# Gated recurrence: six preparation steps of each head issued by GpSimd instead of VectorE

## The chip, the cores and the metric

The kernel runs on one core of one Trainium2 chip. A core has five engines with instruction streams of their own: TensorE (PE, matrix products, with weight loads listed as PEld), VectorE (DVE), ScalarE (ACT), GpSimd (POOL) and SyncE (SP, which here only issues DMAs). They meet through semaphores: an instruction raises a counter when it is done, and another engine waits until the counter has reached a number. All data that the engines work on lie in on-chip memory of 128 partitions (SBUF), and TensorE writes its results to PSUM, a second on-chip memory. The metric is the device time of one execution in microseconds (us); lower is better.

## The reference, cut to what matters

The program is a stack of two blocks over 1024 tokens. The stage in question belongs to the second block: a gated linear recurrence with 4 heads of 128 channels. In chunks of a sequence it computes, per head, with q the queries, f_raw the raw gate, v the values:

```python
f = lower_bound + (1.0 - lower_bound) * jax.nn.sigmoid(f_raw.astype(f32))
k = 1.0 - f
log_f = jnp.log(f)
...
def step(state, inp):
    qc, kc, vc, lfc = inp
    b = jnp.cumsum(lfc, axis=2)
    b_last = b[:, :, -1:, :]
    o_inter = jnp.einsum('bhck,bhkv->bhcv', qc * jnp.exp(b), state)
    rel = jnp.where(causal[:, :, None], b[:, :, :, None, :] - b[:, :, None, :, :], -jnp.inf)
    scores = jnp.einsum('bhik,bhjk,bhijk->bhij', qc, kc, jnp.exp(rel))
    o_intra = jnp.einsum('bhij,bhjv->bhiv', scores, vc)
    state = (jnp.exp(b_last[:, :, 0, :])[..., None] * state
             + jnp.einsum('bhck,bhcv->bhkv', kc * jnp.exp(b_last - b), vc))
    return state, o_inter + o_intra
```

With one layer the lower bound is 0, so f is the sigmoid of the raw gate. The kernel uses chunks of 128 tokens: the output of a chunk is a masked product of queries, keys and values inside the chunk, plus the queries decayed by exp(b) times the state that enters it; the state is updated with the keys times exp(b_last - b).

## The kernel before

Stages run one after the other, each with its own semaphores. The recurrence is `stage_hgrn`. It holds one head at a time in tiles of 128 channels by 1024 tokens, and goes through 4 heads of 8 chunks, 32 units in all.

*Levels.* So that no exponential overflows, the inside of a chunk is split into 7 levels of span L = 1, 2, 4, ..., 64 (`LEVELS`): at each level, tokens in the right half of a block of 2L look back at keys in its left half, with the decay taken against the block's middle. For each level two differences fill a slab of `lev`: for the left half, reference minus the log key (`ref` + `nb`), for the right half `b` minus `ref`. ScalarE turns the slab into exponentials, then VectorE multiplies the right half with the queries (`scaled`). TensorE multiplies each slab with itself (`scores`, L2800), adds the diagonal from `k` and `q` (L2801), VectorE applies the masks (L2766) and TensorE multiplies with the values (`output`, L2818), adding the decayed queries `qb` times the state `S` (L2822).

*Preparation of a head*, `prelude(h, s)`, in 8 steps, on VectorE and ScalarE: softplus and log gate (L2724, L2725), their cumulated sum `b` (L2729), the log keys `nb` (L2732), the differences of the 7 levels (L2709, L2710), the keys' exponents `ke` (last `b` of the chunk plus `nb`, L2743), the scaled queries (L2716), the decayed queries `qb` = q x exp(b) (L2754). The keys `ke` go through ScalarE's exponential, are turned by TensorE (L2787) and copied to `keT` by ScalarE (L2660), for the state updates (`update`, L2809).

*Order.* It is written out by hand. Head 0 is prepared alone. Then, for each unit (head h, chunk c), VectorE masks the scores, updates the state (L2772, L2775) and does step c of the preparation of head h + 1. TensorE does, per unit, the update, the scores of the next unit and the outputs of this one; in chunks 3 and 4 it also turns the keys of the next head. ScalarE follows the same steps. `lev`, `q`, `k`, `eb` and `qb` have two buffers, `b`, `nb` and `ke` one. GpSimd sets the pattern `reset` once and then only issues the stores of finished outputs, two per head.

The instructions that the prediction speaks of, besides these, are elementwise lines of the first block: L1468 and L1573 (an operand times a repeated column or row), L1473 (a mask added to rows), L1461 (a sum of two outputs), L1576 (a product of PSUM and one on-chip tile), L1211 and L1325 (products of two on-chip tiles).

## Time and profile before

| | us |
|---|---|
| median of 3 runs | 3303.75 |
| lowest to highest | 3302.42 to 3304.05 |
| the profiled execution | 3301.2 |
| its span, first to last instruction | 3299.4 |
| TensorE busy in the span | 2966.3 |
| VectorE busy | 1746.7 |
| ScalarE busy | 1262.6 |
| GpSimd busy | 302.3 |
| the recurrence, first load to last output | 1851.5 to 2021.6 |

The span is measured between instructions, the time around it adds 1.8 us. Shares over the whole span say little about this change, as it touches a stage of some 170 us; so the stage is read by itself, from the timelines of its engines. In a row of a timeline come the start in us, the duration, the engine, the line, the operation, the tile written and those read, the shape, and in brackets the idle time of the engine just before, with what ended it. Consecutive instructions of an engine overlap a little: the next starts before the recorded end of the last.

### The profile page before, as it was taken

What the parts mean: (1) busy time and instruction counts of PE and PEld (TensorE: products, weight loads), DVE (VectorE), ACT (ScalarE), POOL (GpSimd) and SP (SyncE); (2) the same over time, 40 slices, a digit from 0 to 9 for tenths busy, and PEclk for the clock granted to TensorE, in tenths of its full rate; (3) what the DMA queues carried; (4) which work ended last, traced back from release to release, by engine and by line L of the source; (5) the groups of instructions that cost most, each with busy time, mean ns of one, the idle gap of its engine ahead of it and who ended that gap; (6) DMA issues with size and microseconds to landing.
All of it is one profiled execution on the core that took longest, in us unless ns stands there. A gap on an engine that the chain in (4) does not pass through costs nothing. (4 is left out here: it accounts for less than half of the span.)

```text
span 3299.4 us, 46849 instructions
## 1 busy us (share of the span) xinstructions
PE 2966.3 (90%) x17182; PEld 2110.1 (64%) x17183; DVE 1746.7 (53%) x2670; ACT 1262.6 (38%) x2003; POOL 302.3 (9%) x447
## 2 busy tenths in 40 slices
PE   7999889779699999987999599668889999999998
PEld 5788667756333333326788597357657888887776
DVE  6221665562543042327744685765558777744554
ACT  5220223350444455544433343511335544534423
POOL 2000002410022222220000000000000000000000
PEclk9999989789799999998999799789999999999999
DMA  6332564833699699873333211101222222263432
GB/s 216 107 97 71 171 207 146 217 98 125 234 384 409 237 387 408 320 316 130 112 114 98 77 49 55 68 2 31 87 77 77 83 90 77 96 217 134 167 109 83
DMA packets 342844, 509.82 MB, mean 155 GB/s; under 512 B 46589, under 2 KB 239940, under 8 KB 339472
## 3 DMA queue, kind: packets, MB, share of 16 engines
q1 hardware_dynamic: 308576, 436.81, 38.2%
q0 software_dynamic: 16336, 44.15, 3.6%
q10 hardware_dynamic: 17760, 26.48, 2.3%
q8 instruction: 118, 1.93, 0.2%
q14 instruction: 54, 0.44, 0.0%
HBM read 431.42 MB, written 85.10 MB: 157 GB/s over the span
## 5 line engine op out<-in xcount | busy, mean ns | idle before, releaser
L2305 PE MATMUL exp_up_psum<-exp_w,exp_x 128*64 128x512 f32 x1536 | 345.2, 603 | 5.7 <-issue 5.1
L2305 PEld LDWEIGHTS exp_up_psum<-exp_w,exp_x 128*64 128x64 f32 x1536 | 107.4, 138 | 209.9 <-issue 208.8
L2228 DVE COPY exp_w<-hN 128x1024 f32<-128x1024 f32 x128 | 90.0, 703 | 261.8 <-PE exp_up_psum L2305 240.8
L2362 ACT ACTIVATE exp_w<-exp_w_raw_down 128x1024 f32 x188 | 185.2, 1055 | 37.7 <-DMA exp_w_raw_down<-in_expert_w_out 37.5
L2322 PE MATMUL exp_down_psum<-exp_w,exp_h_turned 128*64 128x512 f32 x768 | 177.8, 600 | 6.5 <-ACT exp_w L2362 6.5
L2228 DVE COPY exp_w<-exp_w_raw_up 128x1024 f32<-128x1024 f32 x128 | 90.3, 710 | 120.3 <-PE exp_up_psum L2305 108.8
L438 PE MATMUL in_ps_psum<-hN_hi,in_wh 128*128 128x512 f32 x336 | 134.9, 402 | 5.1 <-DVE hN_lo L827 5.0
L439 PE MATMUL in_ps_psum<-hN_lo,in_wh 128*128 128x512 f32 x336 | 132.8, 395 | 0.0
L440 PE MATMUL in_ps_psum<-hN_hi,in_wl 128*128 128x512 f32 x336 | 132.5, 394 | 0.0
L4117 DVE TENSOR_TENSOR up_wl<-up_w,up_wh 128x512 fp32r<-128x512 f32 x133 | 91.8, 691 | 72.9 <-ACT up_wh L3987 72.8
L4162 DVE TENSOR_TENSOR up_lo_B<-up_w,up_hi_B 128x512 fp32r<-128x512 f32 (+1 forms) x66 | 57.4, 870 | 122.9 <-ACT up_hi_B L4034 122.9
L3681 DVE TENSOR_TENSOR in_wl<-in_w,in_wh 128x512 fp32r<-128x512 f32 x91 | 62.6, 691 | 105.1 <-ACT in_wh L3605 105.1
L438 PE MATMUL wout_ps_psum<-mixF_hi,wout_wh 128*128 128x512 f32 x256 | 106.2, 415 | 11.9 <-DVE mixF_lo L1802 10.6
L2322 PEld LDWEIGHTS exp_down_psum<-exp_w,exp_h_turned 128*64 128x64 f32 x768 | 49.8, 136 | 100.4 <-issue 87.4
L430 DVE CAST in_wh<-in_w 128x1024 fp32r<-128x1024 f32 x21 | 14.6, 694 | 184.1 <-PE in_ps_psum L440 184.1
L3987 ACT ACTIVATE up_wh<-up_w 128x512 fp32r<-128x512 f32 x133 | 83.3, 627 | 70.2 <-PE up_z_psum L3931 32.6
L3931 PE MATMUL up_x_psum<-up_hi_T,up_wh 128*128 128x512 f32 x264 | 103.3, 391 | 2.0 <-DVE up_wl L4117 1.3
L3931 PE MATMUL up_x_psum<-up_hi_T,up_wl 128*128 128x512 f32 x264 | 102.8, 390 | 0.0
L3931 PE MATMUL up_x_psum<-up_lo_T,up_wh 128*128 128x512 f32 x264 | 102.8, 389 | 0.0
L440 PE MATMUL wout_ps_psum<-mixF_hi,wout_wl 128*128 128x512 f32 x256 | 102.3, 400 | 0.0
L439 PE MATMUL wout_ps_psum<-mixF_lo,wout_wh 128*128 128x512 f32 x256 | 102.2, 399 | 0.0
L4034 ACT ACTIVATE up_hi_B<-up_w 128x512 fp32r<-128x512 f32 (+1 forms) x66 | 51.0, 772 | 131.1 <-PE up_z_psum L440 106.2
(852 smaller groups left out, 7551.2 us busy)
## 6 DMA issues: line engine op xcount, KB each, us to landing
exp_w_raw_up<-in_expert_w_in SPq DMA_DIRECT2D x128, 512.0 KB, 15.8
exp_w_raw_down<-in_expert_w_out SPq DMA_DIRECT2D x128, 512.0 KB, 15.4
hN<-in_expert_w_in SPq DMA_DIRECT2D x128, 512.0 KB, 15.4
in_w<-in_w_in SPq DMA_DIRECT2D x50, 512.0 KB, 4.0
up_w<-in_ffn_up SPq DMA_DIRECT2D x88, 256.0 KB, 3.3
up_w<-in_ffn_down SPq DMA_DIRECT2D x22, 512.0 KB, 3.5
up_down_a<-ffn_act SPq DMA_DIRECT2D x44, 256.0 KB, 3.4
up_w<-in_ffn_down SPq DMA_DIRECT2D x44, 256.0 KB, 2.6
```

The source lines that it names most:

```text
L438: pe.matmul(out, r(w[0]), r(x[0]), start=start, stop=False)
L439: pe.matmul(out, r(w[0]), r(x[1]), start=False, stop=False)
L440: return pe.matmul(out, r(w[1]), r(x[0]), start=False, stop=stop)
L2228: dve.tensor_copy(w[:, c, :], raw[u][c]).then_inc(s_have[c], 1)
L2305: mm = pe.matmul(pu[lanes(j), :, :], xt[:, c % (KT // 2), lanes(c // (KT // 2))], f[:, :, j * FH:(j + 1) * FH], start=c == 0, stop=c == KT ...
L2322: mm = pe.matmul(py[lanes(j), :], ht[:, k % (KE // 2), lanes(k // (KE // 2))], w[:, c, j * HALF:(j + 1) * HALF], start=k == 0, stop=k == K ...
L2362: act.activation(w[:, KT + k, :], K.exp_down[:, bass.ds(r + k, 1), :].rearrange("p o n -> p (o n)"), ACT.Copy).then_inc(s_down[k], 1)
L3681: dve.tensor_tensor(wl[i % R][:].bitcast(F32R), stationary[op](n), wh[i % R][:], ALU.subtract).then_inc(s_al, 1)
L3931: mm = pe.matmul(out, r32(w[r][:, k, :]), r32(v[o][:, k, :]), start=opens and k == 0 and x == 0, stop=k == 3 and x == 2, skip_group_check= ...
L3987: act.activation(wh[i % R][:].bitcast(F32R), stationary[op](n), ACT.Copy).then_inc(s_ah, 1)
L4117: dve.tensor_tensor(wl[i % R][:].bitcast(F32R), stationary[op](n), wh[i % R][:], ALU.subtract).then_inc(s_al, 1)
L4162: dve.tensor_tensor(d_wl[r][:, 0:n].bitcast(F32R), d_w[r][:, 0:n], d_wh[r][:, 0:n], ALU.subtract).then_inc(s_dwl, 1)
```

## The change

Three parts of the preparation leave VectorE's list for GpSimd's: the keys' exponents `ke`, the differences of the two widest levels (L = 32 and 64, the slabs 5 and 6), and the decayed queries `qb`. The operations and tiles are the same, 128x1024 for `ke` and `qb`, two of 128x512 for each level. GpSimd runs them as one list per head, as soon as the log keys are there; the list for head h + 1 stands ahead of the stores of head h. The differences by GpSimd count on a semaphore of their own (`s_pd`, `ND` = 5 levels stay on `s_d`), ScalarE's `level` waits on the one or the other, VectorE waits for GpSimd's reads before it overwrites `b`, and ScalarE waits for `qb` before it overwrites `eb`.

```diff
--- before.py
+++ after.py
@@ -2607,6 +2607,7 @@
         s_z, s_ls, s_nlk, s_lf, s_b, s_nb, s_d, s_kd, s_qm, s_qb, s_k, s_e, s_eb, s_ke, s_kt, s_ktc, s_lv, s_m, s_su, s_S, s_o, s_oc = (
             K.sem(f"hg_{n}") for n in ("zero", "log1p", "neg_logk", "logf", "b", "logk_b", "diff", "ke_log", "q_scaled", "qb", "k", "exp", "e_cum",
                                        "ke", "turned", "keT", "scores", "masked", "update", "S", "o", "o_copied"))
+        s_pd, ND = K.sem("hg_pool_diff"), NL - 2
         span = lambda t, L: t.rearrange("p (n h l) -> p n h l", h=2, l=L)
         chunks = lambda t: t.rearrange("p (c t) -> p c t", t=P)
         masks = K.const[:, K.const_at["pair1"][0]:K.const_at["pair1"][0] + NS * P].rearrange("p (l t) -> p l t", l=NS)
@@ -2630,7 +2631,33 @@
                 pool.memset(reset[:], 1.0).then_inc(s_z, 1)
                 pool.wait_ge(s_z, 1)
                 pool.memset(chunks(reset[:])[:, :, 0:1], 0.0).then_inc(s_z, 1)
+
+                def diffs(h, n):
+                    L = LEVELS[n]
+                    bs, ns, d = span(b[:], L), span(nb[:], L), span(lev[h % 2][:, n, :], L)
+                    ref = bs[:, :, 0, L - 1:L].to_broadcast([P, T // (2 * L), L])
+                    pool.tensor_tensor(d[:, :, 0, :], ref, ns[:, :, 0, :], ALU.add).then_inc(s_pd, 1)
+                    pool.tensor_tensor(d[:, :, 1, :], bs[:, :, 1, :], ref, ALU.subtract).then_inc(s_pd, 1)
+
+                def prelude(h):
+                    pool.wait_ge(s_nb, h + 1)
+                    if h:
+                        pool.wait_ge(s_kt, 2 * h)
+                    last = chunks(b[:])[:, :, P - 1:P].to_broadcast([P, NC, P])
+                    pool.tensor_tensor(chunks(ke[:]), last, chunks(nb[:]), ALU.add).then_inc(s_kd, 1)
+                    if h >= 2:
+                        pool.wait_ge(s_lv, NC * (h - 1))
+                    for n in range(ND, NL):
+                        diffs(h, n)
+                    pool.wait_ge(s_qv[h % 2], 32 * (h // 2 + 1))
+                    pool.wait_ge(s_eb, h + 1)
+                    if h >= 2:
+                        pool.wait_ge(s_o, NC * (h - 1))
+                    pool.tensor_tensor(qb[h % 2][:], q[h % 2][:], eb[h % 2][:], ALU.mult).then_inc(s_qb, 1)
+                prelude(0)
                 for h in range(H):
+                    if h + 1 < H:
+                        prelude(h + 1)
                     for n in U:
                         pool.wait_ge(s_oc, 2 * h + n + 1)
                         pool.dma_start(out[h * P:(h + 1) * P, n * BANK:(n + 1) * BANK], od[n][:]).then_inc(s_st[n], 16)
@@ -2650,7 +2677,10 @@
                     step.mark(act.activation(le[:], le[:], ACT.Ln, bias=1.0))
 
                 def level(h, n):
-                    act.wait_ge(s_d, 2 * (NL * h + n + 1))
+                    if n < ND:
+                        act.wait_ge(s_d, 2 * (ND * h + n + 1))
+                    else:
+                        act.wait_ge(s_pd, 2 * ((NL - ND) * h + n - ND + 1))
                     act.activation(lev[h % 2][:, n, :], lev[h % 2][:, n, :], ACT.Exp).then_inc(s_e, 1)
 
                 def keys_turned(h, n):
@@ -2668,6 +2698,7 @@
                         act.wait_ge(s_b, h + 1)
                         if h >= 2:
                             act.wait_ge(s_S, nS(NC * (h - 1)))
+                            act.wait_ge(s_qb, h - 1)
                         act.activation(eb[h % 2][:], b[:], ACT.Exp).then_inc(s_eb, 1)
                         level(h, 0)
                         level(h, 1)
@@ -2725,6 +2756,8 @@
                         dve.scalar_tensor_tensor(x[w][:], x[w][:], 0.0, le[:], ALU.min, ALU.subtract).then_inc(s_lf, 1)
                         if h:
                             dve.wait_ge(s_eb, h)
+                            dve.wait_ge(s_kd, h)
+                            dve.wait_ge(s_pd, 2 * (NL - ND) * h)
                         dve.wait_ge(s_lf, h + 1)
                         dve.tensor_tensor_scan(b[:], reset[:], x[w][:], 0.0, ALU.mult, ALU.add).then_inc(s_b, 1)
                     elif s == 1:
@@ -2737,21 +2770,13 @@
                         diffs(h, 1)
                     elif s == 2:
                         diffs(h, 2)
-                        if h:
-                            dve.wait_ge(s_kt, 2 * h)
-                        last = chunks(b[:])[:, :, P - 1:P].to_broadcast([P, NC, P])
-                        dve.tensor_tensor(chunks(ke[:]), last, chunks(nb[:]), ALU.add).then_inc(s_kd, 1)
                     elif s < NL:
-                        diffs(h, s)
+                        if s < ND:
+                            diffs(h, s)
                         if s == 3:
                             dve.wait_ge(s_qv[w], 32 * (h // 2 + 1))
                             scaled(h, 0)
                         scaled(h, s - 2)
-                        if s == 5:
-                            dve.wait_ge(s_eb, h + 1)
-                            if h >= 2:
-                                dve.wait_ge(s_o, NC * (h - 1))
-                            dve.tensor_tensor(qb[w][:], q[w][:], eb[w][:], ALU.mult).then_inc(s_qb, 1)
                     else:
                         scaled(h, s - 2)
                         scaled(h, s - 1)
```

VectorE in head 0, from the log keys of head 1 in chunk 1 to the masking of chunk 3, before (`hg_levels1` is the slab set of head 1, the last number of a shape is the span):

```order
L2732 SCALAR_TENSOR_TENSOR hg_logk_b<-hg_neg_logk,hg_b 128x1024
L2709 TENSOR_TENSOR hg_levels1<-hg_b,hg_logk_b 128x512
L2710 TENSOR_TENSOR hg_levels1<-hg_b 128x512
L2709 TENSOR_TENSOR hg_levels1<-hg_b,hg_logk_b 128x256x2
L2710 TENSOR_TENSOR hg_levels1<-hg_b 128x256x2
L2766 TENSOR_TENSOR hg_att0<-hg_att0_psum,const 128x1024
L2775 SCALAR_TENSOR_TENSOR hg_S0<-hg_S1,hg_e_cum0,hg_su_psum 128x128
L2709 TENSOR_TENSOR hg_levels1<-hg_b,hg_logk_b 128x128x4
L2710 TENSOR_TENSOR hg_levels1<-hg_b 128x128x4
L2743 TENSOR_TENSOR hg_ke<-hg_b,hg_logk_b 128x1024
L2766 TENSOR_TENSOR hg_att1<-hg_att1_psum,const 128x1024
L2775 SCALAR_TENSOR_TENSOR hg_S1<-hg_S0,hg_e_cum0,hg_su_psum 128x128
```

and with the change:

```order
L2765 SCALAR_TENSOR_TENSOR hg_logk_b<-hg_neg_logk,hg_b 128x1024
L2740 TENSOR_TENSOR hg_levels1<-hg_b,hg_logk_b 128x512
L2741 TENSOR_TENSOR hg_levels1<-hg_b 128x512
L2740 TENSOR_TENSOR hg_levels1<-hg_b,hg_logk_b 128x256x2
L2741 TENSOR_TENSOR hg_levels1<-hg_b 128x256x2
L2791 TENSOR_TENSOR hg_att0<-hg_att0_psum,const 128x1024
L2800 SCALAR_TENSOR_TENSOR hg_S0<-hg_S1,hg_e_cum0,hg_su_psum 128x128
L2740 TENSOR_TENSOR hg_levels1<-hg_b,hg_logk_b 128x128x4
L2741 TENSOR_TENSOR hg_levels1<-hg_b 128x128x4
L2791 TENSOR_TENSOR hg_att1<-hg_att1_psum,const 128x1024
L2800 SCALAR_TENSOR_TENSOR hg_S1<-hg_S0,hg_e_cum0,hg_su_psum 128x128
```

The keys' exponents between the differences of level 2 and the masking of chunk 3 (`hg_att1`) are gone; the rows down to the masking of chunk 2 (`hg_att0`) are the same.

GpSimd from the start of the stage (`hg_reset` is the pattern that restarts the cumulated sum in each chunk), before:

```order
L2628 UNCONDITIONAL_BRANCH
L2630 MEMSET hg_reset 128x1024
L2632 MEMSET hg_reset 128x8
L2636 DMA hgrn_o<-hg_o0 128x512
L2636 DMA hgrn_o<-hg_o1 128x512
```

and with the change, in the part for head 1, which follows the same six rows for head 0:

```order
L2647 TENSOR_TENSOR hg_ke<-hg_b,hg_logk_b 128x1024
L2639 TENSOR_TENSOR hg_levels1<-hg_b,hg_logk_b 128x16x32
L2640 TENSOR_TENSOR hg_levels1<-hg_b 128x16x32
L2639 TENSOR_TENSOR hg_levels1<-hg_b,hg_logk_b 128x8x64
L2640 TENSOR_TENSOR hg_levels1<-hg_b 128x8x64
L2656 TENSOR_TENSOR hg_qb1<-hg_q1,hg_e_cum1 128x1024
L2663 DMA hgrn_o<-hg_o0 128x512
L2663 DMA hgrn_o<-hg_o1 128x512
```

Six elementwise instructions of head 1 now stand between the pattern and the first stores.

## Rows read from the trace of the kernel before

**Rows 1.** Busy time by stretch: us, PE, PEld, DVE, ACT, POOL, granted clock, DMA.
```profile
1859.00:1880.00 21.00, 2.20 (x8) 1.43 (x8) 20.82 (x27) 12.25 (x13) 0.00 (x0) 0.50 0.21 67
...
1919.40:1955.10 35.70, 33.37 (x294) 32.84 (x293) 31.66 (x42) 15.69 (x17) 1.08 (x2) 1.00 0.18 62
...
1990.80:2021.00 30.20, 30.11 (x270) 29.92 (x268) 12.08 (x15) 0.65 (x2) 0.54 (x1) 1.00 0.05 19
```

**Rows 2.** Timeline of VectorE, head 0 (start us, us, line, operation, idle before).
```profile
1863.80 1.22 DVE L2732 SCALAR_TENSOR_TENSOR hg_logk_b<-hg_neg_logk,hg_b 128x1024 f32<-128x1024 f32 x1
...
1874.63 0.69 DVE L2710 TENSOR_TENSOR hg_levels<-hg_b 128x512 f32<-128x512 f32 x1
...
1878.17 1.90 DVE L2716 TENSOR_TENSOR hg_levels<-hg_levels,hg_q 128x512 f32<-128x512 f32 x3
```

**Rows 3.** Timeline of VectorE, head 1 with the preparation of head 2.
```profile
1927.00 1.22 DVE L2732 SCALAR_TENSOR_TENSOR hg_logk_b<-hg_neg_logk,hg_b 128x1024 f32<-128x1024 f32 x1
1928.32 0.69 DVE L2709 TENSOR_TENSOR hg_levels<-hg_b,hg_logk_b 128x512 f32<-128x512 f32 x1
...
1930.73 1.22 DVE L2766 TENSOR_TENSOR hg_att<-hg_att_psum,const 128x1024 f32<-128x1024 f32 x1
...
1933.33 1.22 DVE L2743 TENSOR_TENSOR hg_ke<-hg_b,hg_logk_b 128x1024 f32<-128x1024 f32 x1
1934.46 1.22 DVE L2766 TENSOR_TENSOR hg_att<-hg_att_psum,const 128x1024 f32<-128x1024 f32 x1
...
1945.62 1.22 DVE L2754 TENSOR_TENSOR hg_qb<-hg_q,hg_e_cum 128x1024 f32<-128x1024 f32 x1
```

**Rows 4.** Timeline of TensorE, outputs of chunks 1, 2 and 3 of head 1.
```profile
1926.88 2.05 PE L2818 MATMUL hg_o_psum<-hg_att,hg_iT 128*128 128x128 f32 x16 [1.48 <-DVE hg_att L2766]
...
1932.01 2.05 PE L2818 MATMUL hg_o_psum<-hg_att,hg_iT 128*128 128x128 f32 x16 [0.84 <-DVE hg_att L2766]
...
1936.13 1.95 PE L2818 MATMUL hg_o_psum<-hg_att,hg_iT 128*128 128x128 f32 x16
```

**Rows 5.** GpSimd's elementwise lines: count, ns min/median/max, first and last start, form.
```profile
L1473 POOL TENSOR_TENSOR ml_u_rows<-ml_u_rows,const x16: 1263/1268/1373, 597.4 to 666.7; 128x512 f32<-128x512 f32 x16
...
L1468 POOL TENSOR_TENSOR ml_kw<-ml_kT,ml_cols x20: 1037/1039/1317, 583.8 to 665.7; 128x512 f32<-128x512 f32 x20
...
L1211 POOL TENSOR_TENSOR gla_ka<-gla_k,gla_e_inv x16: 722/728/1180, 497.4 to 569.3; 128x256 f32<-128x256 f32 x16
```

**Rows 6.** Timeline in the first block: L1573 alone, then beside a GpSimd add.
```profile
606.85 0.69 DVE L1573 SCALAR_TENSOR_TENSOR ml_qw<-mixF,ml_w_rows 128x512 f32<-128x512 f32 x1 [4.05 <-DMA ml_w_rows<-ml_rows]
...
636.47 1.27 POOL L1473 TENSOR_TENSOR ml_u_rows<-ml_u_rows,const 128x512 f32<-128x512 f32 x1
...
636.91 1.38 DVE L1573 SCALAR_TENSOR_TENSOR ml_qw<-mixF,ml_w_rows 128x512 f32<-128x512 f32 x1
```

**Rows 7.** Timeline, 23 us later: both engines with instructions waiting.
```profile
659.19 1.26 POOL L1473 TENSOR_TENSOR ml_u_rows<-ml_u_rows,const 128x512 f32<-128x512 f32 x1
...
659.62 1.38 DVE L1573 SCALAR_TENSOR_TENSOR ml_qw<-mixF,ml_w_rows 128x512 f32<-128x512 f32 x1
...
660.41 1.72 POOL L1461 TENSOR_TENSOR ml_o<-ml_o 128x512 f32<-128x512 f32 x1
660.92 0.68 DVE L1576 SCALAR_TENSOR_TENSOR ml_probs<-ml_qk_psum,ml_exp_pair 128x512 f32<-128x512 f32 x1
```

**Rows 8.** Timeline earlier in the first block: GpSimd waiting beside two multiplies.
```profile
497.37 1.18 POOL L1211 TENSOR_TENSOR gla_ka<-gla_k,gla_e_inv 128x256 f32<-128x256 f32 x1
...
497.61 0.35 DVE L1325 TENSOR_TENSOR gla_qa<-gla_q,gla_e_mid 64x256 f32<-64x256 f32 x1
...
498.00 0.83 DVE L1325 TENSOR_TENSOR gla_qa<-gla_q,gla_e_mid 64x256 f32<-64x256 f32 x1
```

**Rows 9.** Busy time by stretch in the first block, columns as in the first group.
```profile
624.00:630.00 6.00, 3.56 (x32) 3.40 (x32) 2.94 (x10) 2.30 (x8) 3.16 (x3) 1.00 0.97 237
630.00:634.00 4.00, 4.00 (x22) 4.00 (x23) 2.45 (x9) 2.29 (x8) 0.30 (x1) 0.58 0.40 117
```

## Prediction

> **What bounds the kernel now.** The change touches one stage, the gated recurrence of the second block. I read first the busy time by stretch, then the timelines of VectorE and TensorE for one head, then other stages in which GpSimd and VectorE work at once. [rows 1] separates three regimes. In 1859 to 1880 the preparation of head 0 stands alone: VectorE is busy 20.82 of 21.0 us and everybody waits for it. In 1919.4 to 1955.1, one whole head (chunks of head 1, preparation of head 2), TensorE is busy 33.37 of 35.70 us, VectorE 31.66. In 1990.8 to 2021, the last head, which has nothing to prepare beside it, TensorE is busy 30.11 of 30.20.
>
> Where do TensorE's 2.33 free us of a middle head lie? Almost all in two waits for VectorE's masked scores: 1.48 us ahead of the outputs of chunk 1 and 0.84 ahead of those of chunk 2; ahead of chunk 3 there is none, nor later [rows 4]. 1.48 + 0.84 = 2.32. So from the output of chunk 2 on, TensorE sets the pace of the head. Now compare where the moved work stands [rows 3]: the keys' exponents at 1933.33, after the masking of chunk 2 (1930.73), the decayed queries at 1945.62, the two widest levels near them. All of it comes after the point from which VectorE is no longer late. Taking it from VectorE gains nothing in heads 1 to 3; it can gain only in the preparation of head 0.
>
> **What is removed.** Per head on VectorE: the keys' exponents and the decayed queries, 1.22 us each and 1.13 from start to start (1933.33 to 1934.46 [rows 3]), and four differences of 0.69, started 0.60 apart. 2 x 1.13 + 4 x 0.60 = 4.67 us. For head 0 that is the ceiling of the gain (20.82 of 21.0 are VectorE's); for heads 1 to 3 it is 0.
>
> **What is added.** The same six instructions on GpSimd, issued in one run as soon as the log keys (L2732) are there. Their own time: an ordinary add of 128x512 takes 1.27 us there, 128x256 takes 0.73, and one whose second operand is repeated along the innermost axis 1.04 at 128x512 [rows 5]. A plain 128x1024 is then 1.27 + 2 x (1.27 - 0.73) = 2.35, the repeated kind 1.90 if its fixed part is the plain one's 0.18 (2 x 1.04 - 0.18). The keys' exponents and all four differences have such a repeated operand, the decayed queries have not. Low: 1.90 + 4 x 1.04 + 2.35 = 8.4 us per head; high, all plain: 2.35 + 4 x 1.27 + 2.35 = 9.8. I take the low end, since L1468 is the nearest row; the short rows of 32 and 64 elements keep the high end open.
>
> Here a page speaks for the high end. The Trainium skill, "GPSIMD Engine Reference", section 2.1 Instruction dispatch, says that a body with two inputs gets at most one operand per cycle, some 2.5 cycles an element, which makes no difference for a repeated operand. The row of 1.04 us against 1.27 speaks against it. By the page the sum below would be its upper end.
>
> **What they do to each other.** This decides the case. Alone, VectorE's L1573, which reads two operands from on-chip memory, takes 0.69 us; with a GpSimd add in flight from 636.47 it took 1.38 and ended 0.55 us after that add's end (638.29 against 637.74) [rows 6]. The other way round, a GpSimd add that found L1573 at work took 1.72 instead of 1.27, ending 1.13 after it (662.13 against 661.00) [rows 7]. So they run one after the other. L1576, which reads PSUM and one other operand, keeps its 0.68 inside that same add [rows 7]. Of VectorE's work in our stage the differences, the scaled queries, the log keys and the scan read two on-chip operands; only the masking and the state updates read PSUM. VectorE's differences thus cannot lie beside GpSimd's.
>
> Who comes next when both have a queue? At 659.62 VectorE had been waiting, GpSimd's following add was issued at 660.41, and VectorE got in between [rows 7]. At 497.37 GpSimd was waiting, and got in between two multiplies of VectorE, the second of which stretched from 0.35 to 0.83 [rows 8]. I take turns: one of each.
>
> *A middle head*, in us after the log keys' end (1927.00 + 1.22 = 1928.22 [rows 3]). VectorE's first difference ends at 0.79. Then in turn, a GpSimd instruction adding its time less 0.14 (1.27 - 1.13), a difference 0.55: exponents 2.55, difference 3.10, wide difference 4.00, 4.55, 5.45, 6.00. The masking of chunk 2 starts here, at 5.9 in place of 2.5 (1930.73). Beside it two wide differences run, to 6.90 and 7.90; VectorE's next difference ends at 8.45, the decayed queries at 10.66, its last before chunk 3 at 11.21. Masking of chunk 3 starts at 11.2 instead of 6.24 (1934.46): 4.95 late. TensorE began the outputs of chunk 3 at 1936.13, 0.45 after that masking ended (1934.46 + 1.22), so TensorE is 4.95 - 0.45 = 4.5 us late, and from there on it has no slack to win it back. At the plain rate the same walk ends at 12.57: 5.9 late. The lighter VectorE queue of chunks 5 to 7 gives nothing back, since TensorE bounds them. Three middle heads: 13.5 to 17.6 us.
>
> *Head 0.* The log keys end at 1865.02, the last scaled queries at 1880.07, 15.05 later; 4.75 of these lie after level 4's last difference (1874.63 + 0.69) [rows 2]. With turns, and VectorE never on PSUM: first difference 0.73, exponents 2.49, 3.04, 3.94, 4.49, 5.39, 5.94, 6.84, 7.39, 8.29, 8.84, decayed queries 11.05, 11.60; then VectorE alone, one difference, two scaled levels and the two differences of level 4, 5 x 0.60: 14.6. ScalarE's three remaining exponentials with their two copies follow as now; I take the same 4.75: 19.35, which is 4.3 later (5.7 at the plain rate). The decayed queries in the middle of this run cost 2.2 us, though only chunk 1 wants them.
>
> *TensorE's clock.* In a middle head TensorE now waits 1.5 us, works 4.3, waits some 4.2 (0.84 + 3.4). In another stage, after 6.0 us of which it was busy 3.56, the granted clock of the next 4.0 us was 0.58, between the full 2.4 GHz and the half [rows 9]. One such fall per head would cost 4.0 x 0.42 = 1.7 us, three 5.0. Between 0 and 5.0 I take the middle, 2.5: our wait is the longer one, but it may not come at each head.
>
> Nothing for the rest: the new waits of VectorE (for GpSimd's reads of the old cumulated decays) and of ScalarE (for the decayed queries two heads back) are met half a head earlier; the stores on GpSimd's queue stand behind its run, which ends some 11 us after the log keys, before chunk 4's outputs are copied, and the store semaphore is asked for a head later.
>
> **Sum.** 4.3 + 13.5 + 2.5 = 20.3 us; bounds 17.8 (no clock fall) and 5.7 + 17.6 + 5.0 = 28.3. The profiled execution took 3301.2 us around its span of 3299.4, and the median of the three runs is 3303.75, so I add to the median: 3324, from 3321.6 to 3332.
>
> **Rivals.** *VectorE keeps its place* while it has work ready, and GpSimd slips in only under masking or a wait. For it: VectorE's instructions start 0.60 apart at 0.69 each, so there may be no gap to slip into, and in [rows 8] the second multiply came 0.04 after the first's end. Then the exponents run beside the masking of chunk 2, chunk 3 is masked no later than now, and the middle heads cost 0. In head 0 VectorE goes to its scaled level 3 (7.85), stops there for an exponential that ScalarE has queued behind the keys', and lets GpSimd in: exponents to 9.7, two exponentials to 11.8, and so on to about 16.5, 1.5 late. 3305.3, no change. This is the case that ends on the other side, and it decides if GpSimd's first exponents wait until the masking.
>
> *No exclusion* for these operands: head 0 gains what ScalarE's exponentials leave of 4.67, some 4 us, the middle heads 0: 3299.8, within 0.2%; even the ceiling of 4.67 gives 3299.1. Against it stand both stretched rows. The Trainium skill, "SBUF — State Buffer", section Who interferes with whom, says that a VectorE instruction with two SBUF inputs and a GpSimd instruction that reads SBUF exclude each other. By that page this rival would have no chance at all; the trace agrees for its multiplies and adds.
>
> *GpSimd keeps its place*, all six in a row: VectorE's second difference waits until 0.79 + 8.05 = 8.85, chunk 2 is masked at 10.6 instead of 2.5, each middle head loses 8.1 and head 0 some 4: 28, so 3332. Against it: [rows 7].
>
> **How the numbers follow.** A measurement of this kernel can tell about 0.2% (6.6 us) from no change. Turns 0.70, VectorE first 0.15, GpSimd first 0.09, no exclusion 0.06 (0.02 of it for a gain beyond the bound that I don't see). Faster 0.02, same 0.15 + 0.04 = 0.19, slower 0.79. The forecast and the case of GpSimd first hold 0.79, a little under 8 in 10, so the range reaches down to VectorE first: 3305 to 3334.
>
> **What would show it.** Right: GpSimd's six instructions of a head recorded at 1.4 to 2.8 us where they met VectorE; VectorE's first differences of a head at 1.3 to 2.4 instead of 0.69; TensorE's wait ahead of chunk 2's outputs grown from 0.84 to about 4.2 us; a middle head of 40 to 42 us instead of 35.7; the last head still 30.2; the stage 18 to 24 us longer, all else as before. Wrong: differences at 0.69 throughout with GpSimd's exponents stretched until a masking (VectorE first), or both unstretched (no exclusion). A head that grows with TensorE busy and its granted clock under 1.0 would put the loss on the clock, not on the turns.

## The result and the profile after

| | before | after |
|---|---|---|
| median of 5 runs | 3304.05 | 3324.78 |
| lowest to highest | 3302.42 to 3308.01 | 3320.89 to 3327.38 |
| the profiled execution | 3301.2 | 3325.39 |
| its span | 3299.4 | 3323.6 |
| the recurrence, first load to the next stage's first load | 170.50 | 191.64 |

The ratio of the times is 1.006, with a 95% interval of 1.0049 to 1.0072: the kernel is 0.6% slower, some 20.7 us by the medians; 3324.0 had been predicted. The stage alone grew by 21.14 us. The rest of the difference between the two spans lies in stages that the change does not touch: 1.65 us ahead of the recurrence, 1.41 behind it.

Line numbers have moved: VectorE's differences stand at L2740 and L2741 now, the scaled queries at L2747, the log keys at L2765, the masking at L2791; GpSimd's keys' exponents at L2647, its differences at L2639 and L2640, its decayed queries at L2656; TensorE's outputs at L2843.

Busy time by stretch, the columns of [rows 1]: preparation of head 0, two heads with a preparation beside them, and the last head.

```profile
1861.00:1882.00 21.00, 1.12 (x4) 0.72 (x4) 20.90 (x17) 7.71 (x8) 11.05 (x6) 0.50 0.19 60
1890.38:1930.87 40.49, 34.74 (x294) 34.36 (x293) 33.37 (x36) 15.46 (x17) 11.81 (x8) 0.96 0.04 11
1930.87:1972.50 41.63, 34.92 (x294) 34.53 (x293) 33.59 (x37) 15.58 (x17) 11.23 (x8) 0.92 0.15 54
2013.81:2043.80 29.99, 29.89 (x268) 29.69 (x266) 12.07 (x15) 0.66 (x2) 0.54 (x1) 1.00 0.05 19
```

A middle head grew from 35.7 to 41.6 us. VectorE lost instructions (x42 to x37) and is still busy 33.59 us where it was 31.66 [rows 1]: it is recorded as busy while it stands. The last head, with no preparation beside it, is as before.

VectorE in the preparation of head 0, in answer to [rows 2]:

```profile
1865.62 1.22 DVE L2765 SCALAR_TENSOR_TENSOR hg_logk_b<-hg_neg_logk,hg_b 128x1024 f32<-128x1024 f32 x1
1866.88 0.69 DVE L2740 TENSOR_TENSOR hg_levels<-hg_b,hg_logk_b 128x512 f32<-128x512 f32 x1
1867.49 2.40 DVE L2741 TENSOR_TENSOR hg_levels<-hg_b 128x512 f32<-128x512 f32 x1
...
1875.69 2.84 DVE L2740 TENSOR_TENSOR hg_levels<-hg_b,hg_logk_b 128x512 f32<-128x512 f32 x1
...
1884.10 0.69 DVE L2747 TENSOR_TENSOR hg_levels<-hg_levels,hg_q 128x512 f32<-128x512 f32 x1 [0.74 <-ACT hg_levels L2684]
1885.96 0.69 DVE L2747 TENSOR_TENSOR hg_levels<-hg_levels,hg_q 128x512 f32<-128x512 f32 x1 [1.17 <-ACT hg_levels L2684]
```

VectorE and GpSimd in the preparation of head 2, beside head 1, in answer to [rows 3]:

```profile
1939.58 1.91 POOL L2647 TENSOR_TENSOR hg_ke<-hg_b,hg_logk_b 128x1024 f32<-128x1024 f32 x1 [9.01 <-DVE hg_logk_b L2765]
1939.59 2.44 DVE L2740 TENSOR_TENSOR hg_levels<-hg_b,hg_logk_b 128x512 f32<-128x512 f32 x1
1941.45 1.52 POOL L2639 TENSOR_TENSOR hg_levels<-hg_b,hg_logk_b 128x512 f32<-128x512 f32 x1
1941.95 1.56 DVE L2741 TENSOR_TENSOR hg_levels<-hg_b 128x512 f32<-128x512 f32 x1
...
1946.38 1.21 DVE L2791 TENSOR_TENSOR hg_att<-hg_att_psum,const 128x1024 f32<-128x1024 f32 x1
...
1947.33 2.35 POOL L2656 TENSOR_TENSOR hg_qb<-hg_q,hg_e_cum 128x1024 f32<-128x1024 f32 x1
...
1947.77 2.47 DVE L2740 TENSOR_TENSOR hg_levels<-hg_b,hg_logk_b 128x512 f32<-128x512 f32 x1
...
1950.76 1.21 DVE L2791 TENSOR_TENSOR hg_att<-hg_att_psum,const 128x1024 f32<-128x1024 f32 x1
```

Both engines record an instruction from its start to its end, the standing included. A difference that takes 0.69 us alone ends 0.55 us after the GpSimd step beside it; the next GpSimd step takes 1.5 instead of 1.07 and ends after that difference, and so on in turn. The masking at 1946.38, which reads PSUM, keeps its 1.21. It began 6.89 us after the log keys' end (2.5 before), the one at 1950.76 11.27 (6.24 before).

TensorE's outputs of chunk 2 in heads 0, 1 and 2, and of chunk 3 in head 1, in answer to [rows 4]:

```profile
1906.18 3.01 PE L2843 MATMUL hg_o_psum<-hg_att,hg_iT 128*128 128x128 f32 x16 [4.24 <-DVE hg_att L2791]
...
1947.64 3.78 PE L2843 MATMUL hg_o_psum<-hg_att,hg_iT 128*128 128x128 f32 x16 [5.20 <-DVE hg_att L2791]
...
1953.56 1.95 PE L2843 MATMUL hg_o_psum<-hg_att,hg_iT 128*128 128x128 f32 x16
...
1989.27 3.53 PE L2843 MATMUL hg_o_psum<-hg_att,hg_iT 128*128 128x128 f32 x16 [5.20 <-DVE hg_att L2791]
```

The wait of 0.84 us (0.77 in head 0) has become 4.24 in head 0 and twice 5.20. The sixteen products behind it take 3.0 to 3.8 us instead of 2.05, and the granted clock of the heads is 0.92 to 0.96: part of them ran at the lower level.

### The profile page after: what moved, and what is told of

Same layout as the page of the kernel before. It is cut to its first block and busy times, and to the rows that moved or that the text cites. A ratio compares the mean times of both kernels' runs of the same rounds, so it can differ in the third digit from the quotient of the medians.

```text
span 3323.6 us, 46857 instructions
## 1 busy us (share of the span) xinstructions
PE 2974.7 (90%) x17182; PEld 2116.5 (64%) x17183; DVE 1754.5 (53%) x2646; ACT 1261.6 (38%) x2003; POOL 343.7 (10%) x471
## 5 line engine op out<-in xcount | busy, mean ns | idle before, releaser
L438 PE MATMUL wout_ps_psum<-mixF_hi,wout_wh 128*128 128x512 f32 x256 | 105.1, 411 | 13.5 <-DVE mixF_lo L1802 12.2
L430 DVE CAST in_wh<-in_w 128x1024 fp32r<-128x1024 f32 x21 | 14.6, 693 | 184.1 <-PE in_ps_psum L440 184.1
```

The lines of the kernel that those rows point to most:

```text
L438: pe.matmul(out, r(w[0]), r(x[0]), start=start, stop=False)
```

## The experiments

The theory was that VectorE's steps with two operands from on-chip memory and GpSimd's steps take turns, and that a turn costs time where the masking of chunk 2 or 3 stands behind it. The rivals: the results that GpSimd makes are late for ScalarE and TensorE; any work of GpSimd costs; TensorE's clock is the cause. All numbers in us; the stage is measured from its first load to the next stage's first load, head 0's preparation from VectorE's first softplus to its first masking, a head from its first masking to that of the next. These three come from the one profiled execution of each kernel. The ratio is against runs of the kernel before on the same chip.

| kernel | stage | preparing head 0 | heads 0, 1, 2 | ratio |
|---|---|---|---|---|
| before | 170.50 | 24.93 | 35.62, 35.70, 35.70 | |
| after | 191.64 | 29.47 | 40.49, 41.63, 41.31 | 1.006 |
| spare_adds | 195.06 | 31.69 | 41.85, 41.92, 41.46 | 1.0078 [1.0061, 1.0095] |
| spare_sets | 170.61 | 24.93 | 35.63, 35.70, 35.70 | 1.0011 [1.0001, 1.0021] |
| spare_copies | 192.42 | 29.97 | 40.88, 41.40, 41.19 | 1.0067 [1.005, 1.0083] |
| only_ke | 179.46 | 25.50 | 38.91, 38.89, 37.38 | 1.0038 [1.0026, 1.0049] |
| only_wide | 185.22 | 26.95 | 38.11, 40.61, 40.61 | 1.0053 [1.0033, 1.0073] |
| only_qb | 177.41 | 25.89 | 37.63, 37.72, 37.72 | 1.0025 [1.0015, 1.0036] |
| filler | 190.43 | 29.70 | 40.52, 40.59, 40.60 | 1.0048 [1.0032, 1.0064] |
| wide_filler | 181.26 | 26.95 | 38.12, 39.07, 39.08 | 1.0024 [1.0013, 1.0035] |
| late | 178.76 | 28.92 | 36.88, 36.96, 36.95 | 1.004 [1.0026, 1.0054] |
| late_qb | 171.43 | 25.94 | 35.70, 35.77, 35.79 | 1.0005 [0.9993, 1.0016] |
| spread | 164.20 | 23.78 | 34.56, 33.66, 33.65 | 0.9981 [0.9972, 0.999] |

The whole program's time also carries differences of the other stages of a few us from run to run, so the readings go by the stage.

### What excludes what: spare_adds, spare_sets, spare_copies

Each is the kernel before, and GpSimd gets a list per head that nobody waits for, of adds, of memsets or of copies:

```diff
+pool.wait_ge(s_nb, h + 1)
...
+pool.tensor_tensor(o, last[:, 0:n].to_broadcast([P, n, P]), chunks(reset[:])[:, 0:n], ALU.add)
...
+pool.memset(spare[:, i % 2, :], 1.0)
...
+pool.tensor_copy(spare[:, i % 2, :], reset[:])
```

> The kernel before with all its work left on VectorE, and in each head, from the log keys on, six GpSimd adds of the shapes of the moved steps (five with a repeated operand, 128x1024 and four of 128x512, and a plain one of 128x1024) of the constant pattern into a spare tile that nobody reads. Theory of turns on the two-operand reads: these adds cost as the moved steps did though nothing waits for them. VectorE's first differences of a head take 1.4 to 2.4 us again, the middle heads grow from 35.7 to 41 to 43 us (the turns 5.6 each, the clock 1.2), head 0 by 7.6, as VectorE keeps its 4.67 us of work; the stage 28 us longer, 3332 in all. Rival, that the loss comes from GpSimd's results being late (ScalarE and TensorE waiting for slower steps): 0, so 3304 and heads of 35.7.

> The kernel before, and in each head, from the log keys on, eight GpSimd memsets of 128x1024 of a spare tile, some 7.6 us of GpSimd's time as the moved steps would take alone, that read nothing. Theory of turns on reads: nothing is read, so VectorE's differences stay at 0.69 us, the middle heads at 35.7, the total at 3304. Rival, that any GpSimd work beside VectorE costs (writes or issue included): as the spare adds, some 5 us a head and 3325 to 3332.

> The kernel before, and in each head, from the log keys on, six GpSimd copies of 128x1024 of the constant pattern to a spare tile: one operand is read. The prediction spoke of operations with two operands from on-chip memory on both sides. If both sides need two, VectorE's differences stay at 0.69 us and the stage at 170.5, 3304. If any read of GpSimd excludes VectorE's two-operand steps, VectorE's first differences take as long as one copy more, and the middle heads grow by about 0.8 of six copies' time less TensorE's present reach of 2 us, some 3 to 6 us each: 3318 to 3330.

Timelines of head 1, first of the spare adds, where VectorE's first two differences stand beside them:

```profile
1943.26 7.67 POOL L2645 TENSOR_TENSOR hg_spare<-hg_reset 128x1024 f32<-128x1024 f32 x5 [8.98 <-DVE hg_logk_b L2751]
...
1943.28 2.42 DVE L2728 TENSOR_TENSOR hg_levels<-hg_b,hg_logk_b 128x512 f32<-128x512 f32 x1
1945.62 1.52 DVE L2729 TENSOR_TENSOR hg_levels<-hg_b 128x512 f32<-128x512 f32 x1
```

of the spare memsets:

```profile
1930.03 7.20 POOL L2643 MEMSET hg_spare<- 128x1024 f32 x8 [8.96 <-DVE hg_logk_b L2747]
...
1930.08 0.69 DVE L2724 TENSOR_TENSOR hg_levels<-hg_b,hg_logk_b 128x512 f32<-128x512 f32 x1
```

and of the spare copies:

```profile
1941.11 1.54 DVE L2724 TENSOR_TENSOR hg_levels<-hg_b,hg_logk_b 128x512 f32<-128x512 f32 x1
...
1946.90 1.21 DVE L2781 TENSOR_TENSOR hg_att<-hg_att_psum,const 128x1024 f32<-128x1024 f32 x1
```

with all 24 copies in one row of the view by line (ns, shortest, median and longest, first and last start):

```profile
L2643 POOL COPY hg_spare<-hg_reset x24: 1031/1492/1561, 1867.7 to 1989.2; 128x1024 f32<-128x1024 f32 x24
```

Nothing depends on the spare adds, and the stage is 24.6 us longer (28 were expected): lateness of GpSimd's results is not needed for the loss. They read another tile than VectorE does, so it is not a dispute over one tile either. Eight memsets, 7.20 us in a row, leave VectorE's 0.69 and the stage as they were, so it is neither the presence of GpSimd's work nor its writes. The copies, which read one operand, cost 21.9: here the prediction's words were too narrow. On GpSimd's side one operand read from on-chip memory is enough; on VectorE's side it takes two, since the masking beside the copies keeps 1.21. The Trainium skill, "SBUF — State Buffer", section Who interferes with whom, draws the line just there: a VectorE instruction with two SBUF inputs contends with a GpSimd instruction that reads SBUF, not with one that only writes it. These three runs agree on both sides of the line.

### One step at a time: only_ke, only_wide, only_qb

Each is the kernel before with one of the three moves (the waits around them left out here); first the keys' exponents, then the two widest levels, then the decayed queries:

```diff
+                    pool.tensor_tensor(chunks(ke[:]), last, chunks(nb[:]), ALU.add).then_inc(s_kd, 1)
...
-                        dve.tensor_tensor(chunks(ke[:]), last, chunks(nb[:]), ALU.add).then_inc(s_kd, 1)
```

```diff
+                    for n in range(ND, NL):
+                        diffs(h, n)
...
-                        diffs(h, s)
+                        if s < ND:
+                            diffs(h, s)
```

```diff
+                    pool.tensor_tensor(qb[h % 2][:], q[h % 2][:], eb[h % 2][:], ALU.mult).then_inc(s_qb, 1)
...
-                            dve.tensor_tensor(qb[w][:], q[w][:], eb[w][:], ALU.mult).then_inc(s_qb, 1)
```

> The kernel before with only the keys' exponents moved to GpSimd. Theory of turns: two steps of VectorE ahead of the masking of chunk 2 or 3 meet the one long GpSimd step; a middle head grows by 1.75 us (the step's 1.8 on the shared reads stands ahead of the masking of chunk 2, the 1.13 that VectorE no longer does stand behind it), head 0 by 0.6; the stage by 5.9 us. If the loss were the long list as such (queueing on GpSimd), one step would cost next to nothing and the stage would be 170.5 to 171.

> The kernel before with only the differences of the two widest levels moved to GpSimd, started as soon as the log keys are there. Theory of turns: four GpSimd steps of 0.9 us on the shared reads stand ahead of the masking of chunk 2, which comes late by 3.6 of which TensorE's reach covers none; what VectorE gets rid of lies behind chunk 3. A middle head grows by 2.6 us, head 0 by 1.2, the stage by 9.0.

> The kernel before with only the decayed queries moved to GpSimd, started as soon as the log keys are there. Theory of turns: one GpSimd step of 2.2 us on the shared reads ahead of the masking of chunk 2, the 1.13 it spares VectorE lie behind chunk 3. A middle head grows by 2.2 us, head 0 by 1.1, the stage by 7.7. By dependence alone nothing could be lost, since the decayed queries are wanted a head later: 170.5.

Keys' exponents alone, the heads 0, 1 and 2 by stretch:

```profile
1886.62:1925.53 38.91, 35.77 (x294) 35.30 (x294) 32.42 (x41) 15.58 (x17) 3.59 (x3) 0.93 0.05 12
1925.53:1964.42 38.89, 34.79 (x294) 34.32 (x293) 32.46 (x41) 15.57 (x17) 3.00 (x3) 0.96 0.17 54
1964.42:2001.80 37.38, 33.28 (x294) 32.81 (x293) 32.46 (x41) 12.63 (x14) 3.00 (x3) 1.00 0.12 40
```

and TensorE's timeline, outputs of chunk 2 in heads 1 and 2:

```profile
1939.68 3.57 PE L2827 MATMUL hg_o_psum<-hg_att,hg_iT 128*128 128x128 f32 x16 [2.59 <-DVE hg_att L2775]
...
1978.58 2.05 PE L2827 MATMUL hg_o_psum<-hg_att,hg_iT 128*128 128x128 f32 x16 [2.58 <-DVE hg_att L2775]
```

Each part alone makes the stage longer, by 8.96, 14.72 and 6.91 us. For the keys' exponents the turns are right to 0.1 where the clock stayed up: head 2 is 1.68 longer (1.75 expected), head 0's preparation 0.57 (0.6). Heads 0 and 1 cost 3.3 and 3.2, as the clock fell in them: 38.89 - 37.38 = 1.5 us for a fall, after a wait of the same length (2.59 and 2.58). The decayed queries cost 2.0 in each head (2.2 expected) at a clock of 1.0 throughout. The two widest levels came out right in head 0 only, 2.49 longer (2.6 expected); heads 1 and 2 are 4.9 longer at a clock of 0.96, so that the stage lost 14.72 where 9.0 were expected, and the next section takes that apart. The three losses add up to 30.6, more than the 21.1 of all together; probably the waits and the falls of the clock partly cover one another there, which was not measured by itself.

### The clock by itself: filler, wide_filler

TensorE computes products whose result nobody reads, ahead of its wait for the masked scores of chunk 2; filler is built on the changed kernel, wide_filler on only_wide, with 14 products:

```diff
+                    if c == 2 and h + 1 < H:
+                        for n in range(16):
+                            pe.matmul(pt[:, 0, :], K.c("ident"), K.c("ident"), start=True, stop=True)
                     pe.wait_ge(s_m, u + 1)
```

> The changed kernel with sixteen products of 128x128 by TensorE, whose result nobody reads, ahead of its wait for the masked scores of chunk 2, in heads 0 to 2. If TensorE's clock fell after that wait because it had stood idle there, the granted clock of the three heads goes back from 0.92 to 0.96 to 1.0, the outputs of chunk 2 take 2.05 us again instead of 3.0 to 3.8, the stage gets 3.4 us shorter than with the change (191.6 to 188.2) and the heads some 40.0; the rest of the loss, 17.8, stays, as VectorE is as late as with the change. If the clock had nothing to do with it: 191.6 and heads of 40.5 to 41.6.

> The kernel with only the differences of the two widest levels on GpSimd, and fourteen products of 128x128, whose result nobody reads, by TensorE ahead of its wait for the masked scores of chunk 2 in heads 0 to 2. With the two widest levels alone, the head without a fall of the clock took 38.1 us and the two with one (granted 0.96) 40.6. Theory of turns with the clock apart: all three heads now take 38.0 to 38.3 us (2.4 to 2.6 more than the 35.7 before, the turns alone), the stage some 180.3 instead of 185.2. If the 40.6 came from the turns being taken in another order in those heads: 40.6 stays in two of them.

With filler, head 1 by stretch:

```profile
1927.85:1968.44 40.59, 37.15 (x326) 36.42 (x325) 33.42 (x37) 15.35 (x17) 11.24 (x8) 1.00 0.16 53
```

and TensorE's timeline there, the outputs of chunk 2 and the second turn of the keys in chunk 4:

```profile
1944.63 2.05 PE L2846 MATMUL hg_o_psum<-hg_att,hg_iT 128*128 128x128 f32 x16 [1.64 <-DVE hg_att L2791]
...
1955.93 0.63 PE L2812 MATMUL hg_turn_psum<-const,hg_ke 128*128 128x128 f32 x4 [0.19 <-ACT hg_keT L2690]
```

The clock is back at 1.00 and the outputs at 2.05, so the clock fell because TensorE stood idle in that wait. But the three heads became only 1.72 us shorter together (123.43 to 121.71), not 3.4, and the stage 1.21, as its loading and head 0's preparation, where no filler stands, took 0.5 longer. I had taken the 3.4 from the distance between VectorE's masking of chunk 3 and TensorE's outputs of chunk 3; with the clock up, TensorE comes to that masking earlier and waits there, and again for ScalarE at the second turn of the keys. In head 0 the fall cost nothing at all (40.49 and 40.52). What remains is the price of the turns without the clock: 40.5 - 35.6 and 40.6 - 35.7, 4.9 us a head.

wide_filler confirms the 1.5 us for a fall (40.61 to 39.07) and missed on the rest: two heads stay at 39.07, not 38.1, and the stage at 181.26. The rows put it down to who goes first. Beside head 0 VectorE's first difference starts at 1897.53 and takes 0.69, GpSimd's first step starts at 1897.57; beside head 1 GpSimd's starts at 1935.69, VectorE's at 1935.71, and VectorE's takes 1.60: it stands for one GpSimd step more, and the masking of chunk 2 begins 6.04 after the log keys instead of 5.08. Head 2 is as head 1. VectorE's later start there (0.10 after the log keys instead of 0.04) may come from the wait for the slabs' old contents, which its difference has from the preparation of head 2 on only; no run shows that.

### The place: late, late_qb

The list is held back: in late (keys' exponents on VectorE, the rest on GpSimd) until chunk 3 has been masked, in late_qb (decayed queries alone on GpSimd) until chunk 5 has.

```diff
                     pool.wait_ge(s_nb, h + 1)
+                    if h:
+                        pool.wait_ge(s_m, NC * (h - 1) + 4)
```

(with 6 in the place of 4 in late_qb).

> The changed kernel, but the keys' exponents are back on VectorE, and GpSimd's list of heads 1 to 3 (two widest levels and decayed queries) starts only when chunk 3 of the head before has been masked, from where TensorE is not waiting for VectorE any more. Theory (the loss is made ahead of the masking of chunks 2 and 3, and is hidden later): the middle heads return to 35.7 to 36.2 us, TensorE's wait ahead of chunk 2's outputs to 0.84; head 0, where nothing is late, costs 2.3 more than before; 3306. Rival (the exclusion costs wherever it falls): two thirds of the loss stay, some 3 us a head, 3314 to 3318.

> The kernel with only the decayed queries on GpSimd, but in heads 1 to 3 started when chunk 5 of the head before has been masked, where VectorE's queue is light, and not when the log keys are there. Theory (an exclusion costs only what is late for TensorE): the same step of 2.35 to 2.9 us of GpSimd, stretching one of VectorE's differences or scaled queries by some 2.2 us all the same, costs nothing in the heads, which go back from 37.7 to 35.7 us; head 0 keeps its 1.0, the stage 171.5 instead of 177.4, some 3304.5 in all. If a stretched VectorE step costs wherever it falls, as part of it did with the later list of the two widest levels, by ScalarE: 36.2 to 37.7 a head.

With late, the start of GpSimd's list beside head 1, a difference of level 4 beside the list, ScalarE's first copy of the turned keys, and TensorE's second turn:

```profile
1936.72 0.69 DVE L2738 TENSOR_TENSOR hg_levels<-hg_b,hg_logk_b 128x512 f32<-128x512 f32 x1
1937.01 3.14 POOL L2639 TENSOR_TENSOR hg_levels<-hg_b,hg_logk_b 128x512 f32<-128x512 f32 x1 [16.86 <-issue]
1937.32 0.69 DVE L2739 TENSOR_TENSOR hg_levels<-hg_b 128x512 f32<-128x512 f32 x1
1937.92 1.29 DVE L2745 TENSOR_TENSOR hg_levels<-hg_levels,hg_q 128x512 f32<-128x512 f32 x2
1939.13 1.22 DVE L2792 TENSOR_TENSOR hg_att<-hg_att_psum,const 128x1024 f32<-128x1024 f32 x1
...
1941.66 1.54 DVE L2739 TENSOR_TENSOR hg_levels<-hg_b 128x512 f32<-128x512 f32 x1
...
1944.20 0.58 ACT L2688 ACTIVATE hg_keT<-hg_turn_psum 128x512 f32<-128x512 f32 x1
...
1944.92 0.63 PE L2813 MATMUL hg_turn_psum<-const,hg_ke 128*128 128x128 f32 x4 [1.29 <-ACT hg_keT L2688]
```

With late_qb, the decayed queries, the difference that meets them, and the outputs of chunk 2:

```profile
1934.50 2.05 PE L2829 MATMUL hg_o_psum<-hg_att,hg_iT 128*128 128x128 f32 x16 [0.84 <-DVE hg_att L2777]
...
1945.31 2.35 POOL L2643 TENSOR_TENSOR hg_qb<-hg_q,hg_e_cum 128x1024 f32<-128x1024 f32 x1 [23.50 <-PE hg_o_psum L2833]
...
1946.31 1.90 DVE L2724 TENSOR_TENSOR hg_levels<-hg_b,hg_logk_b 128x512 f32<-128x512 f32 x1
```

late_qb came out as the theory has it: the collision is still there (1.90 instead of 0.68), TensorE is back at its 0.84, the heads at 35.7 to 35.8, the stage at 171.43. late did so in part. The wait ahead of chunk 2 is gone, but the heads keep 1.26 us where 0 to 0.5 were expected, and the stage 8.26: the stretched differences of level 4 hold up ScalarE's exponential, behind it in ScalarE's order stands the copy of the turned keys, and TensorE's second turn waits for that copy, 1.29. Head 0's preparation costs 4.0 where 2.3 were expected; I had counted all that VectorE is spared as a gain, but at the end of that preparation VectorE waits for ScalarE anyway (0.74 and 1.17).

The start of late's list shows something else: turns are not taken at every meeting. GpSimd's first step stood while VectorE ran two differences and two scaled queries one after the other, none of them stretched, and ended 0.94 us after the last of these, under the masking; its row takes 3.14 us beside head 1, 3.45 beside head 0 and 3.46 beside head 2. Behind that masking both engines take turns again. This is the order that the prediction called VectorE keeping its place. In the runs where the list starts with the log keys GpSimd got in after one difference or ahead of it; why it did not here, no run shows.

### The other way: spread

Everything stays on VectorE; the steps are dealt out again, so that little stands ahead of the maskings of chunks 1 and 2: the decayed queries and four scaled levels end up behind chunk 7, and ScalarE's list follows.

```diff
+                    elif s == 1:
                         dve.tensor_tensor_scan(b[:], reset[:], x[w][:], 0.0, ALU.mult, ALU.add).then_inc(s_b, 1)
-                    elif s == 1:
                         dve.scalar_tensor_tensor(nb[:], nlk[:], -1.0, b[:], ALU.mult, ALU.subtract).then_inc(s_nb, 1)
+                    elif s == 2:
                         diffs(h, 0)
                         diffs(h, 1)
-                    elif s == 2:
+                    elif s == 3:
                         diffs(h, 2)
...
-                    if c in (3, 4) and h + 1 < H:
-                        turn(h + 1, c - 3)
+                    if c in (4, 5) and h + 1 < H:
+                        turn(h + 1, c - 4)
```

> All elementwise work stays on VectorE, and GpSimd gets none; the steps of the preparation stand later in its list, so that the maskings of chunks 1 and 2 have less ahead of them: the scan moves from behind chunk 0 to behind chunk 1, the differences begin behind chunk 2, the turns of the keys stand behind chunks 4 and 5. If TensorE's 2.32 us of waits in a middle head are due to what VectorE has ahead of those two maskings, and all later work fits under TensorE, they go: middle heads of 33.4 to 34.5 us instead of 35.7, the stage 5 to 7 us shorter than 170.5, some 3297 in all, 0.2% under the kernel before. If the work that was pushed back is late for the next head instead, the heads stay at 35.7 or grow, and TensorE waits at its keys' turns or at the first scores of the next head.

Head 1 by stretch:

```profile
1916.60:1950.26 33.66, 33.30 (x294) 32.81 (x293) 31.59 (x42) 15.47 (x17) 1.13 (x3) 1.00 0.19 65
```

and its outputs of chunks 1 and 2 in TensorE's timeline:

```profile
1922.21 1.95 PE L2824 MATMUL hg_o_psum<-hg_att,hg_iT 128*128 128x128 f32 x16
...
1926.33 2.05 PE L2824 MATMUL hg_o_psum<-hg_att,hg_iT 128*128 128x128 f32 x16
```

Neither output has a wait any more. A middle head takes 33.66 us, of which TensorE is busy 33.30; the stage is 6.3 us shorter than before, and the kernel took 3296.7 (11 runs) against 3303.55 (18 runs): it beats both kernels, by 0.2% the one before.

## Why the prediction was right, and where it missed

*No gain in heads 1 to 3.* Shown from two sides: late_qb, which takes 1.13 us from VectorE behind chunk 5 and costs TensorE nothing, leaves 35.7 to 35.8; spread, which moves work from ahead of the two waits to behind them, takes away 2.04 of the 2.32 us. That each moved step alone brought no head below 35.7 says less, as each also cost turns.

*Prices on GpSimd.* Predicted at the low end, 1.90 for the keys' exponents, 1.04 for a difference, 2.35 for the decayed queries; where a step did not stand it took 1.91, 1.05 to 1.07 and 2.35, some 8.5 a head. The high end of 9.8, with every step at the plain rate, did not come out. The prediction had read that end out of the rate for two inputs in the Trainium skill's "GPSIMD Engine Reference", section 2.1 Instruction dispatch.

*Turns.* The walk had the maskings of chunks 2 and 3 at 5.9 and 11.2 us after the log keys. Measured: 5.92 and 11.16 beside head 0, 6.89 and 11.27 beside heads 1 and 2. So the alternation held, but its first step, VectorE first, held in two preparations of four. That changes TensorE's wait (5.20, predicted 4.2); with the clock up it does not change the length of the head, since chunk 3 decides (filler, 40.52 against 40.59 and 40.60). With the clock free it may: the fall cost nothing in head 0, where VectorE went first, and 1.04 and 0.71 in the heads 1 and 2. The choice of turns rested on two places in another stage, and it was partly luck that this list met VectorE so: in late VectorE kept its place for four instructions in a row.

*A middle head, 4.5.* This term was too small: it was 4.9 without the clock, 14.7 for three where 13.5 stood in the sum. The walk ended at the outputs of chunk 3; most of what it left out comes after them, at the second turn of the keys, which waits for ScalarE's copy (0.19 in filler's row; with filler the turn starts 0.57 us behind the product ahead of it, in the kernel before 0.28).

*The clock, 2.5 from 0 to 5.0.* The term was too large: 1.72 by filler (123.43 - 121.71). The price of a fall was near (1.7 estimated, 1.5 measured in two kernels), the clock fell in all three heads, and in head 0 the following waits swallowed it. The two misses, +1.2 and -0.8, nearly cancel: 16.41 for the three heads against 16.0.

*Head 0, 4.3.* Measured 4.54. VectorE's last difference of level 4 ended 14.70 after the log keys (14.6 predicted); from there to the end of the last scaled queries it took 5.11, not the same 4.75. Before, VectorE's own steps filled this stretch; now it waits in it for ScalarE's exponentials (0.74 and 1.17 in the last rows of head 0 above). By the prediction's count that is 4.76 later; 0.21 of it came back ahead of the first masking, whose wait went from 3.94 to 3.73.

*The rest*, the waits of VectorE and ScalarE for GpSimd and the stores: the last head shows nothing of them, and the spans differ no more behind the stage (1.41) than ahead of it (1.65). Of the rivals, VectorE first, no exclusion and GpSimd in a row are all excluded for this kernel by the rows of head 1; that the clock alone made the loss is excluded by filler.

## What to carry to other kernels

An engine that is not busy is no free place for work: ask whether its instructions and those of the engine that you relieve can run at once, and look in the trace for two such instructions that overlap. Read from the waits of the pacing engine which work stands ahead of them; moving work behind these waits on the same engine gained 6.3 us here, moving work to another engine lost 21. A wait that grows on TensorE can cost a second time by its clock, but what the clock takes is real only as far as no later wait would have taken it anyway.

## What the runs showed of the hardware that was not expected

- A GpSimd copy with a single operand from on-chip memory excludes VectorE's two-operand steps as an add does (copies 1.03 alone, 1.49 in turns); memsets of 0.95 us do not touch them (0.69).
- Where both engines started from the log keys, the one whose first row starts earlier went first, by as little as 0.01 us (1939.58 and 1939.59 in the changed kernel), and the masking of chunk 2 came 0.96 us later where that was GpSimd (6.04 and 5.08 in wide_filler).
- Turns are not the only order: in late GpSimd's first step stood behind four two-operand instructions of VectorE in all three heads (3.14 to 3.46 us for a step of 1.07), and beside head 0 its row even starts first (1899.73, VectorE's 1899.76).
- The clock did not go by the length of TensorE's wait alone: after 3.02 us (only_qb, heads 1 and 2) the outputs took 2.05 and the granted clock stayed at 1.00, after 2.49 and 2.59 (only_ke, heads 0 and 1) they took 2.67 and 3.57.
